# One level of Strassen for the gate and up projections, and an output projection by token halves

## What was changed

The inner blocks are taken in 22 pairs, in groups of 6, 6, 5 and 5. Pair 0 of each pass is computed as before (`plain`). For the 21 others, gate or up of one pair is a unit: two inner blocks, 1024 tokens, K of 2048, cut in halves in each of the three, and computed by seven half products of 8 matmuls each in place of eight. Five products need sums or differences of weight blocks (bf16, `weight_block_sum`), five need sums of token blocks (bf16, once for each pass, `token_sum`). VectorE joins the products (`combine`, eight operations for a unit); ScalarE copies three of them out of PSUM first and takes SiLU from SBUF. Each weight load lies in one of three slots, by turns.

The output projection is done for both token halves before the feed-forward network, the second half of the tokens first. The residual rows of the second half go to DRAM (x1keep) and its normalised, transposed rows too (hfkeep); they come back when the feed-forward pass over the first half ends. The transposition of the second half's last four tiles lies between the matmuls of the first half's projection. The final norm of the first half is done by VectorE during the start of the second pass. The diff, cut to its core:

```diff
-    wgu_d = din("wgu", [NF, 128, 4096])
-    wd_d = din("wd", [16, 128, 11 * 512])
+    wgu_d = din("wgu", [NF // 2, 2, 128, 4096])
+    wd_d = din("wd", [4, 128, NF, 512])
...
+    x1_d = nc.dram_tensor("x1keep", [T // 2, D], F32, kind="Internal").ap()
+    hf_d = nc.dram_tensor("hfkeep", [2, 128, 8, T // 2], BF16, kind="Internal").ap()
...
+        TILES = (4, 5, 6, 7, 0, 1, 2, 3)
+        PAIRS = (6, 6, 5, 5)
+        PAIR0 = (0, 6, 12, 17)
+        SUMS = ("S2", "S1", "S5", "S6", "S7")
+        PRODUCT_OF = {"S2": 2, "S1": 1, "S5": 5, "S6": 6, "S7": 7}
+        loads = []
+        for hv in (1, 0):
+            loads += [("wo", hv, n, kh) for n in range(4) for kh in range(2)]
         for p in range(2):
+            for g in range(4):
+                loads += [("wgu", p, PAIR0[g] + lp, gu) for lp in range(PAIRS[g]) for gu in range(2)]
+                loads += [("wd", p, g, n, kh) for n in range(4) for kh in range(2)]
+        load_of = {v: i for i, v in enumerate(loads)}
...
+        def units_of(p, g):
+            return [(p, pr, gu) for pr in range(PAIR0[g], PAIR0[g] + PAIRS[g]) if pr > 0 for gu in range(2)]
...
+        B11, B12 = CP.ap[:, :, 0:512], CP.ap[:, :, 512:1024]
+        B21, B22 = QT.ap[:, :, 0:512], QT.ap[:, :, 512:1024]
+        P1, P3, P4 = CP.ap[:, :, 1024:1536], CP.ap[:, :, 1536:2048], QT.ap[:, :, 1024:1536]
+        P6, P7 = B12, B21
+        moving = {1: P1, 2: B11, 3: P3, 4: P4, 5: B22, 6: P6, 7: P7}
+        ORDER = (2, 3, 1, 4, 5, 6, 7)
+        def product_bank(unit, m):
+            group = units_of(unit[0], group_of(unit[1]))
+            return (7 * group.index(unit) + ORDER.index(m) + 8 - 7 * len(group)) % 8
+        def bank_before(unit, m):
+            group = units_of(unit[0], group_of(unit[1]))
+            q = 7 * group.index(unit) + ORDER.index(m) - 8
+            return (group[q // 7], ORDER[q % 7]) if q >= 0 else None
...
+            def bank_wait(unit, m):
+                p, pr, gu = unit
+                b, prior = product_bank(unit, m), bank_before(unit, m)
+                if prior is None and group_of(pr) > 0:
+                    pe.wait_ge(*down_read.at((p, group_of(pr) - 1, 3, TILES[b])))
+                elif prior is None:
+                    pe.wait_ge(*(act_ready if b % 2 else gate_silu).at((p, b // 2)))
+                elif prior[1] in (1, 2, 3):
+                    pe.wait_ge(*copied.at(prior[0] + ("m%d" % prior[1],)))
+                else:
+                    pe.wait_ge(*combined.at(prior[0] + ({4: "c11a", 5: "k", 6: "c22", 7: "c11"}[prior[1]],)))
+            def product(unit, m, block):
+                bank_wait(unit, m)
+                b = product_bank(unit, m)
+                for kc in range(8):
+                    m_ = pe.matmul(bank(b), lhsT=block[kc], rhs=moving[m][:, kc, :], start=(kc == 0), stop=(kc == 7))
+                m_.then_inc(*products[m].mark(unit))
+            def strassen(unit):
+                p, pr, gu = unit
+                def summed(name):
+                    pe.wait_ge(*wsum_ready.at(unit + (name,)))
+                    s_ = wsum(unit, name)
+                    return [s_[:, kc // 4, (kc % 4) * 128:(kc % 4) * 128 + 128] for kc in range(8)]
+                def plain_block(f, kh):
+                    return [raw(unit, f, kh)[:, kc * 128:(kc + 1) * 128] for kc in range(8)]
+                product(unit, 2, summed("S2"))
+                if (pr, gu) == (1, 0):
+                    pe.wait_ge(*hsum_ready.at((p, 1)))
+                product(unit, 3, plain_block(0, 0))
+                product(unit, 1, summed("S1"))
+                product(unit, 4, plain_block(1, 1))
+                product(unit, 5, summed("S5"))
+                if (pr, gu) == (1, 0):
+                    pe.wait_ge(*hsum_ready.at((p, 6)))
+                product(unit, 6, summed("S6"))
+                product(unit, 7, summed("S7"))
...
+            for hv in (1, 0):
+                if hv == 0:
+                    first = [weights("wo", 0, 0, kh) for kh in range(2)]
                     for kh in range(2):
+                        for t in range(4):
+                            out_part(0, 0, kh, first[kh], t)
+                    turn(1, 1, range(8))
+                    for kh in range(2):
+                        for t in range(4, 8):
+                            out_part(0, 0, kh, first[kh], t)
...
+            def copies(unit):
+                p, pr, gu = unit
+                i = unit_no[unit]
+                before = all_units[i - 1]
+                g = group_of(pr)
+                def copy(m, out, gate_step, part):
+                    act.wait_ge(*products[m].at(unit))
+                    if gu == 1:
+                        act.wait_ge(*combined.at(before + (gate_step,)))
+                    elif i > 0:
+                        act.wait_ge(*act_ready.at(before + (part,)))
+                    if m == 3 and gu == 0 and (pr == PAIR0[g] or pr == 1):
+                        last = ("d", p, g - 1, 3, TILES[7]) if g > 0 else ("d", 0, 3, 3, TILES[7]) if p == 1 else ("o", 0, 3, 7)
+                        act.wait_ge(*resid_added.at(last))
+                    act.activation(out=out.ap, in_=bank(product_bank(unit, m)), func=AF.Copy).then_inc(*copied.mark(unit + ("m%d" % m,)))
+                copy(2, m2c, "c21", 21)
+                copy(3, m3c, "c12", 12)
+                copy(1, m1c, "k", 11)
+            def silus(unit):
+                for part, buf_ in ((21, sg[0]), (12, sg[1]), (22, gsum[0]), (11, hsum[0])):
+                    act.wait_ge(*combined.at(unit + ("c%d" % part,)))
+                    act.activation(out=buf_.ap, in_=buf_.ap, func=AF.Silu).then_inc(*gate_silu.mark(unit + (part,)))
...
+            def token_sum(p, m):
+                out, one, two, op = {1: (P1, B11, B22, ALU.add), 3: (P3, B12, B22, ALU.subtract), 4: (P4, B21, B11, ALU.subtract),
+                                     6: (P6, B11, B12, ALU.add), 7: (P7, B21, B22, ALU.add)}[m]
...
+                dve.tensor_tensor(out=out, in0=one, in1=two, op=op).then_inc(*hsum_ready.mark((p, m)))
+            def weight_block_sum(unit, name):
+                i = load_of[("wgu",) + unit]
+                no = 5 * unit_no[unit] + SUMS.index(name)
+                one, two, op = {"S2": ((1, 0), (1, 1), ALU.add), "S1": ((0, 0), (1, 1), ALU.add), "S5": ((0, 0), (0, 1), ALU.add),
+                                "S6": ((1, 0), (0, 0), ALU.subtract), "S7": ((0, 1), (1, 1), ALU.subtract)}[name]
+                if name == "S2":
+                    dve.wait_ge(*w_in[slot_name[i]].at(i))
+                if no >= 6:
+                    before = all_units[(no - 6) // 5]
+                    dve.wait_ge(*products[PRODUCT_OF[SUMS[(no - 6) % 5]]].at(before))
+                elif no == 0:
+                    dve.wait_ge(*hf_out[1].at(0))
+                dve.tensor_tensor(out=wsum(unit, name), in0=raw(unit, *one).rearrange("p (a b) -> p a b", a=2), in1=raw(unit, *two).rearrange("p (a b) -> p a b", a=2),
+                                  op=op).then_inc(*wsum_ready.mark(unit + (name,)))
+            def combine(unit, step):
+                p, pr, gu = unit
+                def read(m):
+                    return bank(product_bank(unit, m))
+                def gate_free(part):
+                    if pr > 1:
+                        dve.wait_ge(*act_ready.at((p, pr - 1, 1, part)))
+                E22 = gsum[gu].ap
+                E21, E12, E11 = (m2c.ap, m3c.ap, m1c.ap) if gu else (sg[0].ap, sg[1].ap, hsum[0].ap)
+                if step == "g":
+                    if pr == PAIR0[group_of(pr)] or pr == 1:
+                        dve.wait_ge(*resid_added.at(added[-1]))
+                    gate_free(22)
+                    dve.wait_ge(*copied.at(unit + ("m3",)))
+                    v_ = dve.tensor_tensor(out=E22, in0=m3c.ap, in1=m2c.ap, op=ALU.subtract)
+                elif step == "c22a":
+                    dve.wait_ge(*copied.at(unit + ("m1",)))
+                    dve.wait_ge(*combined.at(unit + ("g",)))
+                    v_ = dve.tensor_tensor(out=E22, in0=m1c.ap, in1=E22, op=ALU.add)
+                elif step == "c21":
+                    if gu == 0:
+                        gate_free(21)
+                        if pr == 1:
+                            dve.wait_ge(*act_ready.at((p, 3)))
+                    dve.wait_ge(*combined.at(unit + ("g",)))
+                    dve.wait_ge(*products[4].at(unit))
+                    v_ = dve.tensor_tensor(out=E21, in0=read(4), in1=m2c.ap, op=ALU.add)
+                elif step == "c12":
+                    if gu == 0:
+                        gate_free(12)
+                    dve.wait_ge(*copied.at(unit + ("m3",)))
+                    dve.wait_ge(*products[5].at(unit))
+                    v_ = dve.tensor_tensor(out=E12, in0=read(5), in1=m3c.ap, op=ALU.add)
+                elif step == "k":
+                    if gu == 0:
+                        gate_free(11)
```

(191 more changed lines are left out.)

485 lines of the change are left out of this document (254 added, 231 removed).

## What the kernel has to compute

```python
def _swiglu(h, w_gate, w_up, w_down):
    return (jax.nn.silu(h @ w_gate) * (h @ w_up)) @ w_down
...
        mix_x = jnp.concatenate([pool_x, attn_x], axis=-1) @ w_out[layer]
...
        x = x + g_m[:, None] * mix_x
        hf = _rmsnorm(x, norm_ffn[layer]) * (1.0 + sc_f[:, None]) + sh_f[:, None]
        x = x + g_f[:, None] * _swiglu(hf, w_gate[layer], w_up[layer], w_down[layer])

    return _rmsnorm(x, final_norm)
```

## Baseline

| | |
|---|---|
| time, 3 runs | 2879.46, 2987.79 (median), 3299.62 us |
| the profiled execution's own time | 2878.17 us |
| its span, slowest of 8 cores | 2876.6 us |
| TensorE matmul busy | 2728.8 us, 95% of the span |
| VectorE busy | 1065.6 us, 37% |
| ScalarE busy | 722.7 us, 25% |
| mean granted TensorE clock of that core | 0.971 |
| DMA engines, both dynamic queues | 39.2% and 10.9% of 16 engines' span |

### Its profile

How to read it: one execution, slowest core, us unless ns; L and a number is a source line. 1 busy time by engine, 2 the same in 40 slices (tenths; PEclk the granted TensorE clock), 3 DMA queues, 4 the chain that set the end, 5 groups by cost and what they waited for, 6 DMA issues and landing times.

```text
span 2876.6 us, 39738 instructions; the slowest of 8 cores (2859.9 to 2876.6 us)
## 1 busy us (share of the span) xinstructions
PE 2728.8 (95%) x15252; PEld 1336.8 (46%) x15252; DVE 1065.6 (37%) x1756; ACT 722.7 (25%) x1235; POOL 152.1 (5%) x279
## 2 busy tenths in 40 slices
PE   2799999999989999999999999899999999999996
PEld 2444446666444444444444444344444444444442
DVE  2327678885341142133024026441051142133026
ACT  3313678889342000000000012142000000000012
POOL 1002210000000000000000000000000000000000
PEclk8799999999999999999999999899999999999998
DMA  9892138885652444335334348943246237228314
GB/s 218 204 178 35 30 76 268 279 275 177 130 72 55 80 74 78 77 61 94 74 71 83 74 85 184 222 74 62 52 72 109 42 66 125 52 41 137 65 37 141
DMA packets 56088, 311.28 MB, mean 108 GB/s; under 512 B 5184, under 2 KB 5728, under 8 KB 26720
## 3 DMA queue, kind: packets, MB, share of 16 engines
q0 software_dynamic: 40496, 205.71, 39.2%
q1 hardware_dynamic: 15408, 103.02, 10.9%
HBM read 475.58 MB, written 16.79 MB: 171 GB/s over the span
## 4 chain that ended last, share of the span: by engine, by line
PE 85%; DMA 5%; DVE 4%; issue 4%; ACT 1%; DVEq 0%; POOL 0%; ACTq 0%; another core or an unknown queue 0%; SPq 0%; POOLq 0%
PE ps L1112 42%; PE ps L1130 19%; PE ps L347 9%; PE ps L1069 6%; PE ps L476 3%; PE ps L457 3%; DVE arena L854 2%; DMA arena<-wada 2%; DMA out<-arena 1%; DMA arena<-x 1%; ACT arena L556 1%; DMA arena<-wd 1%; DVE arena L1260 1%; PE ps L332 0%; DVE arena L840 0%
## 5 line engine op out<-in xcount | busy, mean ns | idle before, releaser
L1112 PE MATMUL ps<-arena 128*128 128x512 bf16 x5632 | 1222.7, 380 | 9.4 <-DMA arena<-wgu 7.0
L1112 PEld LDWEIGHTS ps<-arena 128*128 128x128 bf16 x5632 | 551.6, 98 | 675.7 <-issue 16.1
L1130 PE MATMUL ps<-arena 128*128 128x512 bf16 x2816 | 613.8, 381 | 4.3 <-DMA arena<-wd 4.3
L1298 DVE TENSOR_TENSOR arena<-ps,arena 128x512 bf16<-128x512 f32 x176 | 121.8, 692 | 1076.3 <-PE ps L1112 1072.1
L1212 ACT ACTIVATE arena<-ps 128x512 f32<-128x512 f32 x176 | 105.1, 597 | 1522.7 <-PE ps L1112 1522.7
L1130 PEld LDWEIGHTS ps<-arena 128*128 128x128 bf16 x2816 | 276.5, 98 | 340.3 <-issue 16.2
L1260 DVE TENSOR_TENSOR arena<-ps,arena 128x512 f32<-128x512 f32 x320 | 221.1, 691 | 336.1 <-PE ps L1130 218.2
L347 PE MATMUL ps<-arena 128*128 128x512 bf16 x1312 | 302.1, 388 | 6.0 <-DVE arena L688 6.0
L644 ACT ACTIVATE arena<-ps 128x1024 bf16<-128x1024 f32 x288 | 277.4, 1021 | 33.2 <-PE ps L457 28.7
L1069 PE MATMUL ps<-arena 128*128 128x512 bf16 x1024 | 232.5, 391 | 12.3 <-DVE arena L1260 12.3
L1262 DVE TENSOR_TENSOR arena<-arena 128x512 f32<-128x512 f32 x320 | 221.6, 693 | 34.0 <-DVE arena L1260 0.9
(11 more groups left out here) (89 smaller groups left out, 988.2 us busy)
## 6 DMA issues: line engine op xcount, KB each, us to landing
arena<-wgu POOLq DMA_DIRECT2D x88, 1024.0 KB, 8.5
arena<-wadat SPq DMA_DIRECT2D x64, 1024.0 KB, 7.1
arena<-wd POOLq DMA_DIRECT2D x30, 1408.0 KB, 11.1
arena<-x POOLq DMA_DIRECT2D x16, 1024.0 KB, 18.1
arena<-wada POOLq DMA_DIRECT2D x8, 2048.0 KB, 32.4
arena<-x SPq DMA_DIRECT2D x16, 1024.0 KB, 10.7
arena<-wo POOLq DMA_DIRECT2D x16, 1024.0 KB, 17.4
out<-arena SPq DMA_DIRECT2D x15, 1024.0 KB, 4.7
```

The lines of the kernel that those rows point to most:

```text
L1112: m_ = pe.matmul(bank(b), lhsT=slot.at(g_ * 2048 + kc * 128, 128), rhs=cat(kc, c0, c0 + 512), start=(kc == 0), stop=(kc == 15))
L1130: m_ = pe.matmul(bank(b), lhsT=actT.ap[:, fl, t * 128:(t + 1) * 128], rhs=slot.at(fl * 512, 512), start=(fl == 0), stop=(fl == 10))
L1298: dve.tensor_tensor(out=actT.ap[:, fl, s_ * 512:(s_ + 1) * 512], in0=bank(2 * (u % 4) + 1), in1=sg[u % 2].ap, op=ALU.mult).then_inc(*act_r ...
```

## Measured

The kernel now needs 4.3% less time.

The changed kernel took 2752.01 us in the median of 4 runs (2743.89 to 2774.26). Against the kernel before on the same chip its time is 0.9566 of it, 95% interval 0.9536 to 0.9596. In a second comparison on another chip it took 2732.47 us beside 2876.24 us (medians), ratio 0.9489 (0.9456 to 0.9522). Ratios leave out executions over 1.5% longer than the fastest of their kernel (2987.79 and 3299.62 us above), and in the first comparison one die ran at a slightly lower granted clock in three of the four executions of the changed kernel and both dies in the other, so where a few microseconds count the second comparison is used.

A forecast was written before the change was run, and what follows sets the result against it. TensorE was taken as the bound. 2878 us before, less 145 for matmuls and 10 at the pass border, plus 24 for stalls, gave 2747; 2755 was said for the thin margin, range 2715 to 2865 us.

The forecast's parts named there:

- VectorE stays under TensorE: In the seven-product units: VectorE needs near 23 us a pair against TensorE's 24.2, so TensorE stays the bound, barely.
- the 0.69 us: VectorE's price per operation in the units: 30 operations make 20.7 us a pair, near 23 with gaps.
- the rival: In the units: bf16 sums at 1.22 us make VectorE the bound, about 2900 us; chances within 2% 0.14, slower 0.09.
- 24 us for stalls: Feed-forward network: 2 us at each of 8 group starts and ends, plus 8 us at the second pass for final norms.
- a credit of 10 us: Border of the passes: projecting the second half earlier removes most of TensorE's 12.3 us wait for residuals, about 10 us.
- the 145: Feed-forward units: 672 matmuls fewer at 0.216 us each save 145 us, all on the path.
- the margin seemed thin: Whole kernel: TensorE's narrow lead over VectorE in the units was the reason to say 2755 us instead of 2747.

## Looking back

### Why the prediction was right

The prediction was 2755 us with a range of 2715 to 2865 us; 2752.01 us was measured, and 2732.47 us in a second comparison on another chip. It was right in its mechanism and in the size of the gain; that it came within 3 us of the first measurement is luck, as the last part shows.

**The cause.** TensorE sets the time of the feed-forward network before and after, and the gain is the 672 matmuls that went, at 0.216 us each, 145 us. It was shown by putting them back: with an eighth product in every unit, and all else as in the changed kernel, the kernel took 1.0007 of the time before (0.9986 to 1.0027), against 0.9489 (0.9456 to 0.9522) for the changed kernel on a chip where both dies had the same clock. (These are two chips; the kernel before took 2877.45 and 2876.24 us on them.) In the first comparison, the die that kept its clock says the same: the medians of its cores' spans before and after are 2867.3 - 2725.5 = 141.8 us apart.

```profile
die 1 (median of its cores): 2867.3 us, clock 0.976
```

```profile
die 1 (median of its cores): 2725.5 us, clock 0.976
```

The rest of the change (the new order of the output projection, the rows kept in DRAM, VectorE's new work) comes to nothing in sum: by the interval of that run it makes the kernel at most 4 us faster or 8 us slower. What each part is worth alone is not shown.

**VectorE stays under TensorE: right, but with more room than forecast.** The prediction took 30 operations a pair of inner blocks (its gate unit and its up unit) of 0.69 us with gaps, near 23 us against TensorE's 24.2, and called TensorE the bound "barely". The mis-sized term is the 0.69 us. An operation is listed with that length, but independent ones start 0.60 us apart, and only where one needs the one just before it is the distance 0.79 us. The trace of the kernel before showed it already, at two residual operations of one tile (L1260, then L1262, which needs it) and the first of the next (start us, length us, operation):

```profile
1803.19 0.68 DVE L1260 TENSOR_TENSOR arena<-ps,arena 128x512 f32<-128x512 f32 x1
1803.98 0.69 DVE L1262 TENSOR_TENSOR arena<-arena 128x512 f32<-128x512 f32 x1
1804.59 0.68 DVE L1260 TENSOR_TENSOR arena<-ps,arena 128x512 f32<-128x512 f32 x1
```

In a stretch of six pairs of the changed kernel VectorE is busy 112.06 of 143.49 us. With the weight sums slowed so that VectorE sets the pace, a pair takes 27.0 us; there two sums in a row take 2.43 us from start to start, against 1.20 us in the changed kernel. Taking ten times the 0.62 us off leaves an estimate of 20.8 us a pair for VectorE's own pace, its waits for ScalarE's copies included, against 24.2 us of TensorE (112 matmuls of 0.216 us): some three microseconds of room, not one. Without any weight sums the time was the same, 2732.07 and 2732.33 us against 2731.53 to 2732.83 us with them.

**The condition of the rival was real, its price too high.** The prediction said that the kernel would end near 2900 us if two-input bf16 sums ran at one element a cycle, 1.22 us each. With sums made to step over every other column (1342 ns in place of 683) the kernel took 1.0023 of the time before, about 2883 us: at that rate of the sums the whole gain is gone. At 1.22 us an estimate from that run is about 2830 us, so some 45 us of the gain would have been left; the rival, too, reckoned with 0.69 us an operation. The rate was argued from a one-input bf16 copy of 1024 columns at 690 ns, which did not show it for two inputs; the two-input sum came out at 683 ns.

**Two smaller terms were wrong, and a lower clock hid it.** The prediction charged 24 us for stalls at group starts, group ends and the late final norms. Measured: the products waited 1.0 us for VectorE and the down projection 5.5 us at eight group ends, 6.5 us in place of 24. The late norms cost nothing: TensorE was busy for all of the 67 us in which the first two of them ran. The charge was for VectorE's lag, and it may come from the same 0.69 us; no run shows that. The 5.5 us are not lag of the weight sums, since they were the same without them. Against it stood a credit of 10 us for the border of the passes. The 12.3 us wait there went, but new waits took its place, so that with the product count as before the kernel was no faster. The chain at the transposition of the second half's last tiles (start us, length us, what; L1382 is VectorE's residual, x1keep the residual rows' place in DRAM) shows one of them:

```profile
852.23 26.36 DMA x1keep<-arena
...
878.70 11.28 DMA arena<-x
...
890.21 0.70 DVE arena L1382
```

The rows of x for the first half can only be loaded when the residual rows that lie there have been stored; the store takes 26.36 us in this traffic. VectorE's residual waits for the load, and its copies of the transposed tiles (L1419), which come behind that residual in its program, wait with it. TensorE's next transposition (L1107) needs them and stands still for 10.8 us:

```profile
891.61 1.90 DVE L1419 TENSOR_SCALAR arena<-ps,arena 128x512 bf16<-128x512 bf16 x4
...
892.75 1.01 PE L1107 MATMUL ps<-arena 128*128 128x128 bf16 x8 [10.79 <-DVE arena L1419]
```

The other wait is at the end. With three weight slots, the load of the last down weights starts only when an earlier block has been used up, and by then TensorE has nothing else to do (chain; L1185 is the down projection, L1670 GpSimd's issue of the load):

```profile
2634.54 34.71 PE ps L1185 x160
...
2669.78 0.52 POOL arena L1670
2670.30 8.36 DMA arena<-wd
...
2678.90 10.82 PE ps L1185 x40
```

That is 9.7 us of wait where the kernel before had none on its profiled core, and after it some matmuls at a granted clock under 1.00, which is 2.4 GHz (columns: us; busy PE, PEld, DVE, ACT, POOL; PEclk, DMA share, GB/s):

```profile
2680.00:2690.00 10.00, 10.00 (x41) 4.17 (x40) 4.34 (x7) 2.15 (x6) 0.00 (x0) 0.85 0.01 2
```

In the profiled executions TensorE's idle time outside of its matmuls rose from 2876.6 - 2728.8 = 147.8 us to 2742.3 - 2582.8 = 159.5 us: about 3 us before the changed part, 4 us less in the projections, 1 us less in the first pass, 14 us more from the second pass to the end.

So 14 us of net cost were forecast beside the 145 (24 less 10), and 8 us were added because the margin seemed thin. About 2 us of cost were there (2732 + 145 = 2877, against 2876 before), 3 on the die that kept its clock in the first comparison. Where both dies kept their clock the forecast was therefore 23 us too high, 2755 against 2732. It lay close to the first measurement because the executions there were longer: in the profiled one, the fastest of the four, the cores of die 0 ran at a mean clock of 0.970 and took 2737.8 us, those of die 1 at 0.976 and 2725.5 us.

### What to carry to other kernels

Where the chain of a stretch is matmuls alone, the value of having fewer is their number times what one costs in that chain, provided that the engine that takes over the work keeps a pace below TensorE's; reckon that pace from start to start of independent operations, not from their listed durations. Keep the two-input sums on 16-bit data with neighbours side by side: with every other column (1342 ns in place of 683) the gain of 145 us was gone. A store that must land before a load into the same place can hold up TensorE through a third engine: VectorE had the copies that TensorE needed queued behind the operation that waited for the load, and 10.8 us were lost so.

### What the runs showed that was not expected

VectorE's records overlap: of independent operations of 0.69 us, one starts every 0.60 us, and two bf16 sums of 683 ns are shown as 1.28 us together with the next operation 1.20 us after their start. A sum that steps over every other column costs 1342 ns, which is more than the 1.22 us estimated from one element a cycle.

TensorE's granted clock fell on one die without any pause in its work. In the first 67 us of products of the second pass, with the DMA engines' share at 1.01, core 0 (die 0) and core 5 (die 1) show (columns as above):

```profile
1883.00:1950.00 67.00, 67.00 (x287) 29.13 (x285) 58.55 (x83) 15.23 (x26) 3.19 (x6) 0.92 1.01 234
...
1883.00:1950.00 67.00, 67.00 (x312) 30.38 (x311) 62.57 (x91) 17.31 (x30) 3.17 (x6) 1.00 1.01 233
```

Both were busy for all of it, and core 0 did 287 matmuls to core 5's 312. The 0.92 is a mean of 1.00, which is 2.4 GHz, and two falls of some 16 us each; finer windows of core 0:

```profile
1888.00:1904.00 16.00, 16.00 (x64) 6.67 (x62) 9.72 (x14) 4.17 (x8) 0.53 (x1) 0.82 1.01 218
1904.00:1928.00 24.00, 24.00 (x113) 10.86 (x112) 22.52 (x33) 5.29 (x10) 1.06 (x2) 1.00 1.02 221
1928.00:1944.00 16.00, 16.00 (x64) 6.68 (x62) 15.69 (x23) 2.69 (x5) 0.73 (x2) 0.83 0.99 231
```

Core 1 falls with core 0; cores 2 and 3 fall once, between these two (0.84 from 1904 to 1922 us on core 2). On the other chip the start of the second pass's products ran at 1.00 on core 0 with a DMA share of 1.02 (326 matmuls in 70 us), so neither the work nor the DMA share explains the fall alone; the cause stays open.
